# The first layer's second feed-forward product in seven block products instead of eight

## The diff under test

In the first layer the feed-forward now goes in 8 chunks of 512 hidden columns: two `ff1` units, then two units of the second product, each K=512 by 512 output columns by 768 tokens, in the halves 256, 256 and 384. Each such unit is seven block products; the partial sums stay in six PSUM banks, some of which carry a sum on from one step to a later one after VectorE has read it. The mixed weight blocks are summed on VectorE or GpSimd, the mixed blocks of the hidden activations on VectorE. The last chunk keeps its second 512 output columns as two ordinary units of 4 K-tiles. A unit of the second product was 8 K-tiles x 2 x 3 passes x 2 groups = 96 matmuls; with 16 units, 1536. Now there are 15 units of 84 matmuls of 384 columns and 96 ordinary ones. The second layer is as before.

```diff
@@ tables and order of the work @@
+ST_LAYERS = (0,)
+ST_CHUNKS = 8
+ST_STEPS = 7
...
+        if l in ST_LAYERS:
+            for q in range(ST_CHUNKS):
+                for j in range(2):
+                    whole(("ff1", l, q, j))
+                for j in range(st_units(l, q)):
+                    groups.append((("st", l, q, j), None, None))
+            if l < DEPTH - 1:
+                whole(("ff2", l, ST_CHUNKS - 1, 2))
+                closing(("ff2", l, ST_CHUNKS - 1, 3))
+            continue
...
@@ loads of W2 @@
+        if kind == "st":
+            f, c = u[2] * LAT, u[3] * LAT
+            return [(None, rows(t["w_ff2"][l][f:f + LAT, :])[:, :, c:c + LAT])]
+        if kind == "ff2" and l in ST_LAYERS:
+            f = u[2] * LAT
+            return [((slice(0, P), slice(0, 4), 0, UC), rows(t["w_ff2"][l][f:f + LAT, :])[:, :, u[3] * UC:(u[3] + 1) * UC])]
...
@@ tables of the block products @@
+        ST_SOURCE = ((0, 0), (0, 1), (0, 0), (0, 0), (1, 0), (1, 1), (0, 1))
+        ST_ADD_OF = {2: 2, 3: 4, 4: 1, 6: 3}
+        ST_BANKS = ((sp_[:, 0, :], sp_[:, 1, :]), (sp_[:, 2, :], sp_[:, 3, :]), (tp[:, :], op_[:, :]))
+        ST_ROLES = ({"x": 0, "y": 1, "z": 2}, {"x": 2, "y": 0, "z": 1}, {"x": 1, "y": 2, "z": 0})
+        ST_ROLE = "xzxyxyx"
+        ST_OPENS = (True, True, False, True, False, False, False)
+        ST_TARGET = ((0, 0), (0, 0), (1, 0), (1, 1), (1, 1), (1, 0), (0, 1))
+        ST_AFTER = {1: 0, 4: 3, 5: 2}
+        ST_BANK_BEFORE = {0: (-1, 1), 1: (-1, 5), 2: (0, 0), 3: (-1, 6), 4: (0, 2), 5: (0, 3), 6: (0, 4)}
...
+        def st_operand(l, step, m):
+            h = st_half(l)
+            k, a = ((2 * m, 0), (2 * m + 1, 0), (4 + 2 * m, 0), (5 + 2 * m, h), (4 + 2 * m, h), (5 + 2 * m, 0), (2 * m + 1, h))[step]
+            return hhi[:, k, a:a + h], hlo[:, k, a:a + h]
+        def st_sum(eng, ops, u, n):
+            done = st_added[u[3]]
+            before = st_adds[u]
+            v = ST_STEPS * st_no[u]
+            if n == 0:
+                eng.wait_ge(landed[index[u] % 2], landed_at[u])
+            else:
+                eng.wait_ge(done, before + n)
+                eng.wait_ge(st_lo, v + n)
+            block = lambda r, c: st_block(u, r, c)
+            if n == 0:
+                ins = ops.tensor_tensor(block(1, 0), block(1, 0), block(1, 1), ALU.add)
+            elif n == 1:
+                ins = ops.tensor_tensor(block(0, 0), block(1, 0), block(0, 0), ALU.subtract)
+            elif n == 2:
+                ins = ops.tensor_tensor(block(0, 1), block(0, 1), block(0, 0), ALU.subtract)
+            else:
+                ins = ops.tensor_tensor(block(0, 0), block(1, 1), block(0, 0), ALU.subtract)
+            ins.then_inc(done, 1)
...
@@ GpSimd @@
+            def st_lower(u):
+                v = ST_STEPS * st_no[u]
+                sums = {0: (0,), 1: (1,), 2: (2,), 3: (3,)} if u[3] else {}
+                for b in range(ST_STEPS):
+                    for n in sums.get(b, ()):
+                        st_sum(pool, nc.gpsimd, u, n)
+                    pool.wait_ge(st_hi, v + b + 1)
+                    nc.gpsimd.tensor_tensor(fb_lo[:, b, :, :, :], st_block(u, *ST_SOURCE[b]), fb_hi[:, b, :, :, :].bitcast(F32), ALU.subtract)\
+                      .then_inc(st_lo, 1)
@@ TensorE @@
+            def strassen(u):
+                _, l, q, j = u
+                v = st_no[u]
+                h = st_half(l)
+                for steps in (((0, 1),) if j == 0 else ((0,), (1,))) + ((2,), (3,), (4,), (5,), (6,)):
+                    for m in range(2):
+                        for step in steps:
+                            if m == 0:
+                                pe.wait_ge(st_lo, ST_STEPS * v + step + 1)
+                            if j == 0:
+                                pe.wait_ge(*upto(l, "h_split", 6 * (2 * q + m) + ST_READY[step]))
+                            for pair in range(2):
+                                if m == 0:
+                                    unit, event = ST_BANK_BEFORE[step]
+                                    if v + unit >= 0:
+                                        pe.wait_ge(st_out, 2 * ST_STEPS * (v + unit) + 2 * event + pair + 1)
+                                out = st_bank(u, step, pair)[:, 0:h]
+                                high, low = st_operand(l, step, m)
+                                wh, wl = fb_hi[:, step, m, pair, :], fb_lo[:, step, m, pair, :]
+                                pe.matmul(out, wh, high, start=(ST_OPENS[step] and m == 0), stop=False, skip_group_check=True)
+                                pe.matmul(out, wh, low, start=False, stop=False, skip_group_check=True)
+                                mm = pe.matmul(out, wl, high, start=False, stop=(m == 1), skip_group_check=True)
+                                if m == 1:
+                                    mm.then_inc(st_done, 1)
@@ ScalarE @@
+            def tile_high(l, q, j, ct):
+                cs = chunks_of(("ff1", l, q, j))
+                act.wait_ge(*upto(l, "h_sq", ff_index(l, q, j, cs[0]) + len(cs) // 2 * (ct + 1)))
+                if q:
+                    act.wait_ge(st_done, 2 * ST_STEPS * (st_no["st", l, q - 1, 1] + 1))
+                w = h_width(l, q, ct)
+                nc.scalar.activation(hhi[:, 2 * j + ct, 0:w], nsq[:, ct, 0:w], ACT.Copy).then_inc(ls(l, "h_hi"), 1)
+            def mixed_high(l, q, j):
+                h = st_half(l)
+                for i, (ct, half) in enumerate(T_PARTS):
+                    act.wait_ge(h_mixed, 4 * (16 * l + 2 * q + j) + i + 1)
+                    nc.scalar.activation(hhi[:, 4 + 2 * j + ct, h * half:h * half + h], nsq[:, ct, h * half:h * half + h], ACT.Copy)\
+                      .then_inc(ls(l, "h_hi"), 1)
+            def block_high(u, b):
+                v = st_no[u]
+                if b == 0:
+                    act.wait_ge(landed[index[u] % 2], landed_at[u])
+                if v:
+                    act.wait_ge(st_done, 2 * ST_STEPS * (v - 1) + 2 * b + 2)
+                if b in ST_ADD_OF:
+                    act.wait_ge(st_added[u[3]], st_adds[u] + ST_ADD_OF[b])
+                nc.scalar.activation(fb_hi[:, b, :, :, :], st_block(u, *ST_SOURCE[b]), ACT.Copy).then_inc(st_hi, 1)
+            def feed_forward_st(l):
+                act.wait_ge(*upto(l, "xn2", 2 * KT))
+                for b in range(3):
+                    block_high(("st", l, 0, 0), b)
+                for q in range(ST_CHUNKS):
+                    for j in range(2):
+                        u = ("ff1", l, q, j)
+                        for ct in range(2):
+                            for c in chunks_of(u):
+                                if c[0] == ct and not (u in SEG_MAJOR and c in chunks_of(u)[:2]):
+                                    relu(l, q, j, c)
+                            tile_high(l, q, j, ct)
+                            if j == ct == 0:
+                                for b in range(3, ST_STEPS):
+                                    block_high(("st", l, q, 0), b)
+                        mixed_high(l, q, j)
+                        if j == 0:
+                            after_unit(u)
+                    if st_units(l, q) == 2:
+                        for b in range(ST_STEPS):
+                            block_high(("st", l, q, 1), b)
+                    after_unit(("ff1", l, q, 1))
+                    if q < ST_CHUNKS - 1:
+                        for b in range(3):
+                            block_high(("st", l, q + 1, 0), b)
+                if l < DEPTH - 1:
+                    lambdas(l + 1)
+                    for k in range(4):
+                        act.wait_ge(st_out, 2 * ST_STEPS * (st_no["st", l, ST_CHUNKS - 1, 0] + 1))
+                        if k >= 2:
+                            act.wait_ge(*upto(l + 1, "acc1", k - 1))
+                        nc.scalar.activation(nsq[:, min(k, 1), :], xT[:, k, :], ACT.Square).then_inc(ls(l + 1, "sq1"), 1)
+                    u = ("ff2", l, ST_CHUNKS - 1, 2)
+                    after_unit(u)
+                    squares(l + 1, 1, 2, u)
+                    u = ("ff2", l, ST_CHUNKS - 1, 3)
+                    closing_squares(l + 1, 1, u, 0)
+                    norm(l + 1, 1, lambda: closing_squares(l + 1, 1, u, 1))
@@ VectorE @@
+            def tile_low(l, q, j, ct):
+                n = 2 * q + j
+                w = h_width(l, q, ct)
+                dve.wait_ge(*upto(l, "h_hi", 6 * n + ct + 1))
+                V.tensor_tensor(hlo[:, 2 * j + ct, 0:w], nsq[:, ct, 0:w], hhi[:, 2 * j + ct, 0:w].bitcast(F32), ALU.subtract)\
+                 .then_inc(ls(l, "h_split"), 1)
+            def mixed(l, q, j):
+                n = 2 * q + j
+                h = st_half(l)
+                part = lambda ct, half: nsq[:, ct, h * half:h * half + h]
+                dve.wait_ge(*upto(l, "h_split", 6 * n + 2))
+                for i, (x, y, op) in enumerate((((1, 1), (0, 1), ALU.subtract), ((0, 1), (0, 0), ALU.subtract),
```

(172 more changed lines are left out.)

15 lines of the change are left out of this document (11 added, 4 removed).

## What the kernel has to compute

```python
def squared_relu_mlp(h, w1, w2):
    return jnp.square(jax.nn.relu(h @ w1)) @ w2
...
x = x + mod_l[5] * squared_relu_mlp(modulate(x, norm2_g[layer], mod_l[3], mod_l[4]), w_ff1[layer], w_ff2[layer])
if need_ctx:
    ...
    ctx = ctx + mod_c[5] * squared_relu_mlp(modulate(ctx, norm2_g[layer], mod_c[3], mod_c[4]), w_ff1[layer], w_ff2[layer])
```

## Baseline

| what | value |
|---|---|
| device time, median of 3 | 2229.66 us (2228.38 to 2230.45) |
| the profiled execution | 2232.24 us |
| its span | 2230.4 us |
| PE busy | 2058.7 us (92%) |
| DVE busy | 1016.9 us (46%) |
| ACT busy | 764.1 us (34%) |
| POOL busy | 694.3 us (31%) |
| mean granted TensorE clock | 0.960 |
| from 1150 to 1200 us (in the first layer's feed-forward): PE busy | 50.00 us of 50.00, clock 1.00 |

### One profiled run, no edit

The page is one execution under the profiler, slowest core; times in us unless marked ns, Lnnn a source line. Parts: engine busy times, 40 slices in busy tenths (PEclk is TensorE's granted clock), DMA queues, the critical chain, the costliest instruction groups (busy, mean ns, idle before and its releaser), DMA issues.

```text
span 2230.4 us, 31947 instructions
## 1 busy us (share of the span) xinstructions
PE 2058.7 (92%) x13264; PEld 1723.8 (77%) x13264; DVE 1016.9 (46%) x1746; ACT 764.1 (34%) x1263; POOL 694.3 (31%) x566
## 2 busy tenths in 40 slices
PE   4899898989989999999999988998999888999998
PEld 3777786777877788888888877777787777778787
DVE  4555447836865521312212354445857755121122
ACT  2333324535454421312223233323454364232231
POOL 0232212013732232232223313213024523444452
PEclk8899998989999999999999998998999989999999
DMA  8320000452421122112111122010242312322321
GB/s 262 79 65 20 29 30 20 152 133 73 153 76 48 48 64 69 57 57 70 63 57 57 57 53 72 20 38 20 93 124 95 114 57 76 95 95 86 102 79 74
DMA packets 178352, 169.08 MB, mean 76 GB/s; under 512 B 29392, under 2 KB 174880, under 8 KB 178080
## 3 DMA queue, kind: packets, MB, share of 16 engines
q1 hardware_dynamic: 177408, 163.89, 24.2%
q10 hardware_dynamic: 800, 3.15, 0.4%
HBM read 159.15 MB, written 2.10 MB: 72 GB/s over the span
## 4 chain that ended last, share of the span: by engine, by line
PE 78%; DVE 11%; ACT 4%; issue 3%; DMA 2%; SPq 2%; POOL 1%; DVEq 0%; ACTq 0%; POOLq 0%
PE gp L893 54%; PE sp L1126 3%; PE sp L1277 3%; PE gp L1163 2%; PE tp L1143 2%; PE gp L947 2%; SPq L728 1%; DMA raw<-in_w_mod 1%; PE sp L1117 1%; PE gp L917 1%; DVE small L2229 1%; PE op L1143 1%; PE op L1163 1%; PE sp L1024 1%; PE gp L919 1%
## 5 line engine op out<-in xcount | busy, mean ns | idle before, releaser
L804 POOL TENSOR_TENSOR wlo<-raw,whi 128x512 fp32r<-128x512 f32 x386 | 517.1, 1370 | 1264.6 <-ACT whi L1440 1264.4
L893 PE MATMUL gp<-xhi,whi 128*128 128x512 f32 (+1 forms) x1416 | 514.8, 364 | 30.4 <-DVE xlo L2005 21.6
L893 PE MATMUL gp<-xhi,wlo 128*128 128x512 f32 (+1 forms) x1416 | 502.5, 355 | 0.0
L893 PE MATMUL gp<-xlo,whi 128*128 128x512 f32 (+1 forms) x1408 | 501.2, 356 | 0.0
L893 PEld LDWEIGHTS gp<-xhi,whi 128*128 128x128 f32 x1416 | 274.3, 194 | 75.7 <-issue 19.2
L1440 ACT ACTIVATE whi<-raw 128x2048 fp32r<-128x2048 f32 (+1 forms) x100 | 187.4, 1874 | 360.7 <-PE gp L893 352.4
L893 PEld LDWEIGHTS gp<-xhi,wlo 128*128 128x128 f32 x1416 | 273.2, 193 | 38.9
L893 PEld LDWEIGHTS gp<-xlo,whi 128*128 128x128 f32 x1408 | 272.6, 194 | 38.1 <-issue 1.5
L893 PE MATMUL gp<-hhi,whi 128*128 128x512 f32 (+1 forms) x752 | 270.0, 359 | 9.6 <-issue 5.0
L893 PE MATMUL gp<-hlo,whi 128*128 128x512 f32 (+1 forms) x752 | 268.5, 357 | 0.0
L893 PE MATMUL gp<-hhi,wlo 128*128 128x512 f32 (+1 forms) x752 | 268.4, 357 | 0.0
(11 more groups left out here) (395 smaller groups left out, 3253.6 us busy)
## 6 DMA issues: line engine op xcount, KB each, us to landing
raw<-in_w_ff SPq DMA_DIRECT2D x64, 1024.0 KB, 5.3
raw<-in_w_mod SPq DMA_DIRECT2D x48, 1024.0 KB, 5.3
raw<-in_w_in SPq DMA_DIRECT2D x20, 1024.0 KB, 5.3
raw<-in_w_in SPq DMA_DIRECT2D x24, 256.0 KB, 4.6
bias<-e SPq DMA_DIRECT2D x96, 32.0 KB
raw<-in_w_out SPq DMA_DIRECT2D x12, 256.0 KB, 3.0
xin<-in_x ACTq DMA_DIRECT2D x1, 2048.0 KB, 9.8
raw<-in_w_out SPq DMA_DIRECT2D x16, 128.0 KB, 3.5
```

The costliest lines, as they stand in the source:

```text
L804: nc.gpsimd.tensor_tensor(wlo[:, s % 2, ks, :], raw[:, index[splits[s]] % 2, ks, :], whi[:, s % 2, ks, :].bitcast(F32), ALU.subtract)\
L893: mm = pe.matmul(out, lhs, rhs, start=(i == 0 and j == 0), stop=(i == KT - 1 and j == 2))
```

## A guess before measuring

TensorE was taken to set the pace, so matmuls removed are time removed unless new waits appear. 2230 - 31 (matmuls) + 40 (step 2) + 12 (relu) + 8 (layer's end) = 2259, taken as 2257 us; range 2232 to 2280.

## On the chip

The edit cost 1.8% of the run time.

The changed kernel took 2269.93 us (median of 4 runs, 2268.08 to 2273.91); the kernel before, run beside it, 2229.11 us (2228.38 to 2230.45). The ratio is 1.0185, 95% interval 1.0167 to 1.0202: slower by 41 us. 2257 us was forecast, with a range of 2232 to 2280.

A forecast was written before the change was run, and what follows sets the result against it.

The forecast's parts named there:

- Saved by fewer matmuls: Second product on TensorE: 15 of 16 units go from 96 matmuls to 84, 180 fewer, giving 31 us.
- The wait ahead of step 2: TensorE waits in each of 8 chunks for step 0's add-back, about 5 us each, 40 us given back.
- VectorE's chain: Behind a chunk's last ff1 group: 3.3 us up to the low part, four mixing sums, four low parts, add-back; 9.3 us.
- The second ff1 unit's relu waits for the first one's mixing and stands behind a weight copy: In each chunk's ff1, only two banks cover 8.4 us, so TensorE loses some 1.5 us per chunk, 12 us.
- The end of the layer: The norm's squares and sums precede the add-back freeing the short units' banks, which hide half as much: 8 us.
- Two us were taken off: From the sum of 2259 us to the forecast 2257 us, since some of the added waits will overlap.
- The way to the other side: VectorE finishes in 6 rather than 9 us, relu wait hidden; waits return about 15 us: 2215 us. Chance of faster: 0.15.

## Looking back

### Why the prediction was right, and where it missed

The main cause of the measured outcome: in each of the eight chunks TensorE stands still ahead of the third of the seven block products (step 2) of the chunk's first unit, since this step needs a PSUM bank that VectorE empties only behind eight mixing instructions of the hidden activations. The waits came to 37.5 us, and the granted clock, which fell to half behind each, took 16 us more; together more than the 34 us that the smaller number of matmuls saved. With that mixing shrunk to 16 of 384 tokens in seven of the eight chunks (the rest of it left out), the kernel took 2230.1 us, as much as the kernel before.

- Saved by fewer matmuls: 31 us were forecast, 180 matmuls less at about 0.175 us each. The trace has 34 us, since the 1260 that stay as 384-column ones also start 0.1735 us apart instead of 0.1756 us on average. Right.
- The wait ahead of step 2: about 5 us in each of eight chunks, 40 us, was forecast by adding up VectorE's chain in its program order. Measured: 4.65 us in seven and 5.0 us in one, 37.5 us, and what ended each was the add-back of step 0 that was named. Right, and shown by the run with the narrow mixing. The forecast put the chain at 9.3 us behind the ff1 group, though its terms add up to 9.0 (3.3 + 2.7 + 2.4 + 0.6). In the trace it took 8.8 us, from the end of the last ff1 matmul (854.5 us) to the release (863.3 us). Its sizes were off in opposite directions: the mixed low parts took 3.0 us rather than 2.4 because the last of them ran beside GpSimd (with GpSimd held back they took 1.97 us), the steps ahead of the mixing took 2.8 us rather than 3.3, and the four sums 2.3 us rather than 2.7.
- The clock behind the waits was not in the sum at all. This is the larger miss. With useless matmuls in the wait, which kept the clock up, the kernel took 2254.3 us instead of 2269.9. The clock's 16 us are more than the 13 us by which the forecast of 2257 us lay too low. The 6 us of small waits between the products of the kernel before, which went with the change, were not in the sum either and hid a part of the miss.
- "The second ff1 unit's relu waits for the first one's mixing and stands behind a weight copy: some 1.5 us per chunk, 12 us." This step failed. In seven chunks these waits came to 0.3 us together. In the first they came to 10.9 us, 9.1 of them in one piece. There the relu did stand behind the weight copy, but because the load of the next ff1 weights could be issued only once GpSimd had finished a W2 block's low parts, at 764.8 us. The total was near the 12 us by chance. Its cause is read from the two timelines and was not tried by itself.
- The end of the layer: 8 us were forecast, 13 us measured, 11 of them waits and 2 the clock. The first of its waits, 6.8 us for the add-back behind the norm's sums, is the one that was named; before, the wait at the corresponding place was 2.1 us. The forecast named the squares and sums alone. Of the 6.8 us, 2.9 lie behind the last sum, in small instructions and a memset of 1.74 us that VectorE's order puts ahead of the add-back.
- Two us were taken off because waits might overlap. TensorE's waits stand one behind another on its timeline, and nothing came off.
- The way to the other side, with VectorE's chain done in 6 us, did not come about. With step 0's add-back moved ahead of the mixed low parts the kernel still took 2263.2 us: the bank of step 0 came back 3 us earlier, and the low parts, three of four now beside GpSimd, grew from 3.0 to 5.2 us and put off step 2's bank. Only with GpSimd held back as well did the time fall, to 2239.5 us.

### What to carry to other kernels

When an algorithm saves matmuls by elementwise work, busy shares say little: add up, in program order, what the other engine does between TensorE's last independent matmul and the instruction that gives the next bank back, and set it against the matmuls that can run meanwhile. Price a recurring wait of TensorE with the lower clock behind it, here 1.4 to 2.6 us for each wait of 4.65 us. Before moving an instruction into a gap of VectorE's order, look at what GpSimd does in that gap.

### What the runs showed of the hardware

- VectorE instructions with two SBUF inputs and GpSimd's elementwise ones block each other as wholes. A low part of 128x384 took 0.55 us with GpSimd idle (1.96 us for four in a row) and 1.63 to 1.65 us where it met a GpSimd instruction, one for one, while GpSimd's grew from 1.3 us to between 1.4 and 1.6 us. With step 0's add-back ahead of the low parts three of the four met one, and the four took 5.23 us; holding GpSimd back in that kernel brought 1.96 us again and 24 us of kernel time. By the Trainium skill ("SBUF — State Buffer", the section on two separate sides) the shared ports are an exclusive lock that is held for a whole instruction; these runs agree, with the 1.64 us. An add-back with one PSUM input kept 0.55 us beside GpSimd.
- The clock fell to half behind the eight waits of 4.6 to 5.0 us in the changed kernel, and behind all eight of 3.56 to 5.04 us in the same kernel with GpSimd held back. With step 0's add-back moved ahead of the low parts, each chunk had a wait of 1.6 us and then one of 2.1 to 2.8 us, and the clock fell in three of the eight chunks. With that order and GpSimd held back, it fell in none of the seven chunks with the wait of 1.6 us alone, and it fell in the one where 2.1 us followed. In the changed kernel the lower clock lasted for 9 to 17 matmuls.
- A stream of 384-column matmuls, each with its own weights, ran at one start in 0.1735 us, and one of 512 columns at 0.233 us: about 0.45 ns a column, with no extra price for the smaller form.
